# A gated-linear-attention decoder layer on eight cores: sharing the last stage's columns between two engines, a third slot for the merge weights, and another order in the HGRN part

## What was changed

Three edits, and what they need in semaphores:

- **Last stage.** With YD = 512, ScalarE scales and GpSimd adds `ln_b` only on columns 512 to 1023. Columns 0 to 511 get scale and bias in one VectorE instruction (`dve_bias`), placed after the next tile's `(z + nm) * ln_g`. The store of a tile waits for both engines; ScalarE waits for VectorE's use of the inverse deviation of four tiles before.
- **Merge weights** go round three slots: the two halves of `wu[0]` and the first half of `wu[1]`. Chunk 2 is asked for after the last HGRN product r1 instead of after chunk 0; chunk dc+3 after chunk dc. The tiles xt2 and xt3 (tokens for the last stage), which lay in the first half of `wu[1]`, swap places and are loaded after chunk 5.
- **HGRN steps.** TensorE takes r1 ahead of `pe_mid` (outer products, samples' projections); VectorE takes the scan of head 1 ahead of the copy of v1.

```
 # TensorE, pe_hgrn
         pe_fm(e, st, "r", 0)
+        pe_fm(e, st, "r", 1)
         pe_mid(e, s)
-        pe_fm(e, st, "r", 1)
         pe_late(e, s)
 # VectorE, HGRN steps
                 dve_scan(e, st, 0)
+                dve_scan(e, st, 1)
                 dve_v(e, st, 1)
-                dve_scan(e, st, 1)
                 dve_early(e, s)
 # merge weights
+    fws = [wu[0][:, 0:4096], wu[0][:, 4096:8192], wu[1][:, 0:4096]]
-    ld_fw = [sig(f"ld_fw{i}") for i in range(2)]
+    ld_fw = [sig(f"ld_fw{i}") for i in range(3)]
+        e.wait_ge(fill_done.s, fill_done.at("r", 31, 1))      # GpSimd, ahead of the merge items
+        pool_fw(e, 2)
-            if k in last_of and dc < 6:
+            if k in last_of and dc < 5:
                 e.wait_ge(f1_done.s, f1_done.at(k, 3))
-                pool_fw(e, dc + 2)
+                pool_fw(e, dc + 3)
-    xw = [... for i in (4, 5, 6, 7, 0, 1, 2, 3)]
+    xw = [... for i in (4, 5, 6, 7, 2, 3, 0, 1)]
 # SyncE: xt0, xt1 as before, xt2, xt3 after chunk 5
-        for ti in range(4):
+        for ti in range(2):
+            sp_x(e, ti)
+        e.wait_ge(f1_done.s, f1_done.at(last_of[5], 3))
+        for ti in range(2, 4):
             sp_x(e, ti)
 # last stage: store, GpSimd, ScalarE, VectorE
+            e.wait_ge(y_dve.s, y_dve.at(ti))
             e.wait_ge(y_pool.s, y_pool.at(ti))
-            e.tensor_tensor(y[0:m, :], y[0:m, :], lnb[0:m, :], op=ALU.add)
+            e.tensor_tensor(y[0:m, YD:D], y[0:m, YD:D], lnb[0:m, YD:D], op=ALU.add)
+            if ti >= 4:
+                e.wait_ge(y_dve.s, y_dve.at(ti - 4))
-            e.activation(out=y[0:m, :], in_=y[0:m, :], func=AF.Copy, scale=r[0:m, :])
+            e.activation(out=y[0:m, YD:D], in_=y[0:m, YD:D], func=AF.Copy, scale=r[0:m, :])
+            if ti > 0:
+                dve_bias(e, ti - 1)
+        dve_bias(e, ntile - 1)
+    def dve_bias(e, ti):
+        ...
+        e.wait_ge(ln_dve.s, ln_dve.at(ti, "g"))
+        e.wait_ge(norm_act.s, norm_act.at(ti, "rstd"))
+        e.scalar_tensor_tensor(y[0:m, 0:YD], y[0:m, 0:YD], rs2[ti % 4][0:m, :], lnb[0:m, 0:YD], op0=ALU.mult,
+                               op1=ALU.add).then_inc(y_dve.s, y_dve.up(ti))
```

More of the change, by code:

```diff
@@ L26 @@
 EPS = 1e-5
+YD = 512
 QSC = 128.0 ** -0.5
@@ L202, in build_program @@
     sb.cur = (nc.sbuf_base + 63) // 64 * 64 + 8 * TT * 2 + 16 * TT * 2
-    xw = [sb.alloc(f"xt{i}", [128, D], F32) for i in (4, 5, 6, 7, 0, 1, 2, 3)]
-    xt = xw[4:] + xw[:4] + xt
+    xw = [sb.alloc(f"xt{i}", [128, D], F32) for i in (4, 5, 6, 7, 2, 3, 0, 1)]
+    xt = xw[6:] + xw[4:6] + xw[:4] + xt
+    fws = [wu[0][:, 0:4096], wu[0][:, 4096:8192], wu[1][:, 0:4096]]
     sigs = {}
@@ L250, in build_program @@
     s0_dve, so_dve, son_dve = sig("s0_dve"), sig("so_dve"), sig("son_dve")
-    mrg_dve, z_dve, ln_dve = sig("mrg_dve"), sig("z_dve"), sig("ln_dve")
+    mrg_dve, z_dve, ln_dve, y_dve = sig("mrg_dve"), sig("z_dve"), sig("ln_dve"), sig("y_dve")
     ebl_pool, qe_pool, conv_pool = sig("ebl_pool"), sig("qe_pool"), sig("conv_pool")
@@ L463, in pool_program @@
             e.wait_ge(norm_act.s, norm_act.at(ti, "x"))
-            e.tensor_tensor(y[0:m, :], y[0:m, :], lnb[0:m, :], op=ALU.add).then_inc(y_pool.s, y_pool.up(ti))
+            e.tensor_tensor(y[0:m, YD:D], y[0:m, YD:D], lnb[0:m, YD:D], op=ALU.add).then_inc(y_pool.s, y_pool.up(ti))
     def pool_t1(e, p):
@@ L477, in pool_fw @@
     def pool_fw(e, dc):
-        i = dc % 2
-        e.dma_start(out=wu[0][:, i * 4096:(i + 1) * 4096], in_=fw_d[dc]).then_inc(
-            ld_fw[i].s, ld_fw[i].up(dc, by=16))
+        e.dma_start(out=fws[dc % 3], in_=fw_d[dc]).then_inc(
+            ld_fw[dc % 3].s, ld_fw[dc % 3].up(dc, by=16))
     def pool_ebl(e, st, h):
@@ L836, in pe_merge @@
             if b == 0:
-                e.wait_ge(ld_fw[dc % 2].s, ld_fw[dc % 2].at(dc))
+                e.wait_ge(ld_fw[dc % 3].s, ld_fw[dc % 3].at(dc))
             for i in range(4):
@@ L858, in pe_merge @@
                     pe_sample_ssq(e, 7)
-                w0 = (dc % 2) * 4096 + i * 1024
-                w = wu[0]
+                w0 = i * 1024
+                w = fws[dc % 3]
                 if i < 2:
@@ L995, in act_program @@
             y = yt[ti % 6]
-            e.activation(out=y[0:m, :], in_=y[0:m, :], func=AF.Copy, scale=r[0:m, :]).then_inc(
+            e.activation(out=y[0:m, YD:D], in_=y[0:m, YD:D], func=AF.Copy, scale=r[0:m, :]).then_inc(
                 norm_act.s, norm_act.up(ti, "x"))
@@ L1436, in dve_final @@
                                    op1=ALU.mult).then_inc(ln_dve.s, ln_dve.up(ti, "g"))
+            if ti > 0:
+                dve_bias(e, ti - 1)
+        dve_bias(e, ntile - 1)
+    def dve_bias(e, ti):
+        m = min(128, TT - ti * 128)
+        y = yt[ti % 6]
+        if ti == 0:
+            e.wait_ge(ld_lnb.s, ld_lnb.at())
+        e.wait_ge(ln_dve.s, ln_dve.at(ti, "g"))
+        e.wait_ge(norm_act.s, norm_act.at(ti, "rstd"))
+        e.scalar_tensor_tensor(y[0:m, 0:YD], y[0:m, 0:YD], rs2[ti % 4][0:m, :], lnb[0:m, 0:YD], op0=ALU.mult,
+                               op1=ALU.add).then_inc(y_dve.s, y_dve.up(ti))
     with nc.Block() as block:
```

## The program it belongs to

```
h = x @ w_in ; gq,gk,gv,gr,ga,hq,hf,hi,hr,mg_a,mg_b = split(h)
A (GLA, 4 heads, dk 128, dv 256):   q,k,v, log decay from ga -> chunked recurrence -> head RMS norm * silu(gr)
B (HGRN2, 8 heads, 128 x 128):      f = lb + (1-lb)*sigmoid(hf), k = (1-lb)*sigmoid(-hf), q = silu(hq), v = hi
                                    -> chunked recurrence -> head RMS norm * silu(hr)
recurrence: S_t = diag(exp(g_t)) S_{t-1} + k_t v_t^T ;  o_t = S_t^T q_t
merged = sigmoid(mg_a) * (o_a @ w_br_gla) + sigmoid(mg_b) * (o_b @ w_br_hgrn)
y = merged @ w_out
z = alpha*x + y ; out = (z-mean)/sqrt(var+eps) * ln_g + ln_b
```

## The kernel as it stood

| | us |
|---|---|
| time, median of 3 runs (lowest to highest) | 901.71 (901.07 to 911.81) |
| the profiled execution's own time | 902.99 |
| its span (slowest core, core 0) | 901.2 |
| spans of the 8 cores | 893.6 to 901.2 |
| HGRN part (f0 of step 16 to the first merge product) | 256.7 to 575.3 |
| merge | 575.3 to 815.8 |
| last stage | 815.8 to 901.2 |

### Its profile

The page is one execution under the profiler, slowest core; times in us unless marked ns, Lnnn a source line. Parts: engine busy times, 40 slices in busy tenths (PEclk is TensorE's granted clock), DMA queues, the critical chain, the costliest instruction groups (busy, mean ns, idle before and its releaser), DMA issues.

```text
span 901.2 us, 17880 instructions; the slowest of 8 cores (893.6 to 901.2 us)
## 1 busy us (share of the span) xinstructions
PE 821.7 (91%) x5706; PEld 476.3 (53%) x5762; DVE 506.3 (56%) x941; ACT 462.8 (51%) x752; POOL 359.5 (40%) x365
## 2 busy tenths in 40 slices
PE   7899999999999989898898989799699999999871
PEld 2456656566665556554555555455355555554330
DVE  1346666666676676778777667822122222225896
ACT  2366666674765666776666577523011111115654
POOL 4034344444444455455545544622112222113654
PEclk9999999999999999999999999999899999999997
DMA  8962825536543325434342552214508220116422
GB/s 125 165 114 98 158 85 130 107 100 136 109 115 89 89 74 134 94 90 107 89 83 71 136 105 85 59 54 137 98 1 140 48 48 16 32 47 226 198 93 97
DMA packets 52330, 89.66 MB, mean 99 GB/s; under 512 B 29344, under 2 KB 34912, under 8 KB 51088
## 3 DMA queue, kind: packets, MB, share of 16 engines
q1 hardware_dynamic: 42704, 59.16, 22.5%
q0 software_dynamic: 9536, 29.36, 19.9%
HBM read 85.18 MB, written 26.28 MB: 124 GB/s over the span
## 4 chain that ended last, share of the span: by engine, by line
PE 71%; DVE 11%; issue 8%; ACT 5%; DMA 3%; DVEq 0%; POOLq 0%; POOL 0%; ACTq 0%; SPq 0%
PE R L874 24%; PE R L656 23%; PE R L668 11%; DVE yt L1435 4%; DVE P L1273 2%; PE O L713 2%; PE O L890 2%; PE X L698 1%; ACT yt L996 1%; PE O L718 1%; DMA wu<-fw 1%; PE X L890 1%; DMA kd<-keT 1%; DMA xT<-xb 1%; PE R L682 1%
## 5 line engine op out<-in xcount | busy, mean ns | idle before, releaser
L656 PE MATMUL R<-xT,wu 128*128 128x512 bf16 x1248 | 290.5, 381 | 10.6 <-DVE S L1354 5.0
L656 PEld LDWEIGHTS R<-xT,wu 128*128 128x128 bf16 x1280 | 121.0, 98 | 143.1 <-issue 16.0
L469 POOL TENSOR_TENSOR G<-G,rst 128x512 f32<-128x512 f32 x64 | 93.7, 1482 | 96.9 <-ACT rst L1063 96.9
L874 PE MATMUL R<-xT,wu 128*128 128x413 bf16 (+1 forms) x640 | 121.1, 342 | 9.6 <-DMA wu<-fw 7.1
L668 PE MATMUL R<-wu,xT 128*128 128x256 bf16 x1024 | 123.5, 275 | 1.4
L874 PE MATMUL R<-onT,wu 128*128 128x413 bf16 (+1 forms) x640 | 118.8, 338 | 0.5 <-DVE so L1363 0.5
L446 POOL TENSOR_TENSOR mT<-m,thb 128x413 bf16<-128x413 f32 (+1 forms) x40 | 42.2, 1055 | 180.1 <-DVE thb L1412 180.1
L668 PEld LDWEIGHTS R<-wu,xT 128*128 128x128 bf16 x1024 | 98.2, 98 | 19.7 <-issue 5.2
L1408 DVE SCALAR_TENSOR_TENSOR m<-tha,R 128x413 f32<-128x413 bf16 (+1 forms) x40 | 23.4, 586 | 150.8 <-PE R L874 150.8
L1136 ACT ACTIVATE tha<-R 128x413 bf16<-128x413 f32 (+1 forms) x40 | 20.7, 517 | 152.4 <-PE R L874 152.4
L493 POOL TENSOR_TENSOR Sbf<-P,EbL 128x512 bf16<-128x512 f32 x64 | 65.9, 1038 | 76.9 <-DVE P L1273 76.9
(11 more groups left out here) (149 smaller groups left out, 1147.7 us busy)
## 6 DMA issues: line engine op xcount, KB each, us to landing
S<-s SPq DMA_DIRECT2D x32, 512.0 KB, 3.8
s<-S SPq DMA_DIRECT2D x32, 512.0 KB, 3.3
wu<-wh POOLq DMA_DIRECT2D x16, 512.0 KB, 7.5
wu<-fw POOLq DMA_DIRECT2D x8, 1024.0 KB, 10.3
xt<-xtok SPq DMA_DIRECT2D x16, 512.0 KB, 9.2
y<-yt SPq DMA_DIRECT2D x16, 512.0 KB, 2.6
wu<-wg POOLq DMA_DIRECT2D x12, 512.0 KB, 11.1
xT<-xb POOLq DMA_DIRECT2D x3, 1024.0 KB, 29.9
```

What stands on the lines that cost most here:

```text
L469: e.tensor_tensor(G[p.w2][:, j, :], G[p.w2][:, j, :], rst[:, 0 if p.gla else j, :], op=ALU.mult).then_inc(t1_pool.s, t1_pool.up(p.s, j))
L656: mm = e.matmul(bank, lhsT=wu[st.slot][:, col:col + 128], rhs=xT[:, c, st.t0:st.t0 + BLK], start=(c == 0), stop=(c == 7))
L874: mm = e.matmul(bank[:, 0:n], lhsT=w[:, w0 + c * 128:w0 + (c + 1) * 128], rhs=rhs, start=(c == 0), stop=(c == 7))
```

## Timing with the edit

The kernel now needs 5.1% less time.

The changed kernel takes 858.76 to 860.1 us against 901.07 to 911.81 before; the ratio is 0.949, with a 95% interval of 0.943 to 0.955. 861 us had been forecast. Whole-kernel times are those of executions in which neither group of four cores ran slowed, and where cores 0 to 3 had a somewhat lower granted clock than cores 4 to 7 (w_only, l_only, h_only, r1_only), stages are compared instead, on the median of cores 4 to 7. The profiled execution took 860.1 us, its span is 858.2 us (core 5). Core 0, which was the slowest before, is at 856.2.

What follows compares the result with a forecast made beforehand. TensorE was taken to bound the kernel, losing time to HGRN waits, merge weights and a VectorE-GpSimd loop in the last stage. Core 4: 900.4 - 20.6 - 7.7 - 11.5 = 860.6, then + 1.8 - 1.3 = 861 us; range 850 to 880.

Steps and rivals of the forecast that it cites:

- Pace 3.8 us: Last stage: time from one tile's z to the next falls from 4.82 to 3.8 us, 8.3 us gained.
- 4.82 us loop: Last stage before: GpSimd's bias, VectorE's blocked multiplication and ScalarE's scaling follow in turn, 4.82 us a tile.
- the tail: Last stage, from the last z to the end: 12.8 us before, 9.6 after, 3.2 gained.
- the small remaining collision: Last stage: VectorE's two-input instruction would wait 0.3 us for GpSimd and end at N+5.44 instead of N+5.32 us.
- 7.7 to 9.3 us forecast: Merge weights: earlier loading removes the wait for chunk 2 and slow matmuls; 9.3 us on core 0, 7.7 on core 4.
- a wait for `s_kb`: HGRN, four steps with s%4 = 1: the key transposition waits for s_kb, 1.7 us returning each time, 6.8 in all.
- the sample update's return at v0: HGRN, three steps with s%4 = 3: scores 0 and v0 wait about 0.9 us for the sample update, 2.7 in all.
- I price denser work at nothing: HGRN: no clock loss from a busier TensorE, since in GLA steps the clock stays near 1; size zero.
- The 30.1 us "to be had at most": HGRN: waits of 25.1 us ahead of the outer products plus 5.0 at f1, taken as the most to gain.
- lock-step in the last stage: Rival: GpSimd's port still sets the last stage's pace, 4.9 us a tile, time about 871 us; chance 0.13.
- late scan: Rival: GpSimd's multiplications precede the second HGRN scan, 30 us lost, time about 921 us; chance 0.03.
- the second one's waits: Rival: HGRN outputs wait for GpSimd's states, or kd arrives late; 8 to 12 us gained, about 871 us; chance 0.17.

Runs made afterwards that it cites:

- w_only: Kernel before with only the three slots of merge weights (and xt2, xt3 moved): merge 231.0 us against 239.7 with the old slots.
- l_only: Kernel before with only the last stage's columns shared between VectorE and ScalarE/GpSimd: last stage 74.9 us against 85.6.
- h_only: Kernel before with only the new order of HGRN steps (r1 and scan 1 earlier): 527.4 us to the merge against 554.8.
- r1_only: Kernel before with only r1 moved ahead of the outer products, scans as before: 541.9 us to the merge against 554.8.
- pool_fill: Kernel before, GpSimd's last-stage addition of ln_b replaced by four half-width zero fills that don't read SBUF: z to z 3.46 us.
- pool_copy4: Kernel before, GpSimd's last-stage addition replaced by four half-width copies out of SBUF: z to z 3.46 us on cores 0 to 3.
- keys_early: Changed kernel with VectorE's small sample work (which makes s_kb) ahead of the prompt's keys in steps with s%4 = 1: ratio 0.952.
- scan_only: Kernel before with only scan 1 moved ahead of the copy of v1, TensorE's order as before: ratio 0.977.
- combo: Changed kernel with small sample work ahead of keys, key transpositions ahead of the sample-state store, VectorE at 640 columns: 850.18 us, ratio 0.940.

## Looking back

### Why the prediction was right, and where its sizes were off

**Last stage.** Pace 3.8 us forecast, 3.83 measured; 11.5 us forecast, 10.7 measured. That the two engines exclude each other is borne out by the single instructions of pool_fill and pool_copy4. That this made the 4.82 us loop is the sum of the rows, and fits l_only; pool_fill's pace of 3.46 us alone doesn't show it, since the copies, which do read, reach it as well. Of the shortfall 0.4 us is the tail (10.0 us from the last z to the end of core 5, where 9.6 had been reckoned), the rest the pace. That GpSimd comes to lie under z is right, and the small remaining collision (L1447 at 1.38 and 1.64) is the one reckoned.

**Merge weights.** 7.7 to 9.3 us forecast, 8.7 measured alone, 7.6 on core 0 with all edits. The wait and the slow matmuls behind it went as forecast. The slow matmuls were the clock: on core 0 it was granted at 0.50 from 642.7 to 649.5 us before, and not below 1.00 anywhere in the merge after. What core 0 gave back is at the merge's entry.

**HGRN order.** 20.6 us forecast, 27.4 measured alone. The mechanism stands: second scan ahead of GpSimd, outer products without a wait on silu, a wait for `s_kb` of 6.0 us where 6.8 had been put, and the sample update's return at v0 (L678), 0.7 us of the 2.7. The forecast is a sum of TensorE's waits, and as such it came out well: h_only has 20.3 us less idle time than l_only. That it came so close is partly luck, since 5.9 us ahead of the outer products, put at nothing, stayed in TensorE's weight loads, and the update's return was put too high.

The term that was mis-sized is the one put at nothing, "I price denser work at nothing". Its reason was taken from the GLA steps, where the clock stays near 1. In the HGRN steps it did not: 5.1 us were lost to it on core 0 before (three drops), 1.7 after (one). Of the 6.5 us of busy time that went with the stalls, 4.0 are the clock. Some of the rest is the restart of the matmuls behind a stall, counted as busy: on core 0 the outer products, 112 records in both, take 10.8 us before and 8.6 after at the same mean length. The 30.1 us "to be had at most" bounded the idle time (29.6 us in l_only) and not the gain. The prediction also told the two moves as one; that the scan removes more idle time than the bank order, and that the clock's drops go with the scan and not with the bank order, came only from the runs.

**Sum.** 860.6 us of span was forecast for the slowest core, 858.2 measured. HGRN gave more than forecast, the merge's entry and the last stage a little less. None of the rivals came: no lock-step in the last stage, no late scan. Of the second one's waits, kd's is 0.3 us in the change and appeared in earnest only in keys_early; the outputs' wait for GpSimd's states appeared only in r1_only (2.4 us). The slowest core was core 5, not the core 4 of the forecast.

### What to carry to other kernels

Where an instruction of VectorE takes twice its usual time in a row of the trace, look at what GpSimd started just before: moving one of the two by half a microsecond in program order was worth more here than either of the other two edits. The idle time of the bound engine bounds what its waits can give back, not the whole gain: read the granted clock behind the stalls as well, window by window, since a mean of 0.98 over the stage hid three drops to 0.50. And where a stage can fall into a loop like that of the last stage, look at several cores: how early it falls in differed here by 4.5 us of stage time. And when a wait is removed, expect the next one in the same place of the schedule: here `s_kb`, then kd behind a store, and only with both gone did the slowest core gain.

### What the runs showed of the hardware

- A scan of 128x512 takes 1.20 to 1.23 us alone and 2.32 behind GpSimd's multiplication that reads SBUF. Where a VectorE instruction with two SBUF inputs is issued first, it is GpSimd that is stretched (a 128x512 copy 1.65 us instead of 0.61).
- A blocked `(z+nm)*ln_g` of 128x1024 ends 1.09 us after GpSimd's addition (kernel before) and 1.07 us after its copy (pool_copy4, core 4), where it takes 1.28 unblocked.
- GpSimd's fills of 128x512 (0.52 us) run inside VectorE's two-input instruction and neither is slowed.
- TensorE's granted clock fell to 0.50 for 3.4 us behind some stalls of the HGRN part (three times on core 0 before, never in scan_only and combo) and for 6.8 us about the 7.13 us wait of the merge.
- How late kd comes, with the same program, varied from core to core (0.4 to 5.6 us of waiting in keys_early); why the cores differ was not tried.
